# Modulation chunks: four summed by VectorE behind the first gates, four in the first FFN, eight left between the mixer's first steps

## What was changed

Chunks 8 to 11 are loaded in two pairs into tiles of their own (`ME`) while the first gates run. VectorE multiplies each of their eight 256-column parts by `silu(c)` of that part and adds them up, and TensorE sums over the partitions with one matmul against ones per pair, between the token chunks of the values. Chunks 20 to 23 are loaded one by one into one tile (`MLT`) during the first FFN and go the same way, a chunk every eight steps. The other eight stay on the old path: 12 and 13 now stand inside the first `gla_scores`, between the scores and the transposes, 14 behind it; 15 and 16 inside the second, 17 behind it; 18 and 19 further on.

```diff
-    nxt = 8
+    late = {11: (12, 13, 14), 13: (15, 16, 17), 16: (18,), 18: (19,)}
     for i in range(10, 22):
-        n = 2 if i < 14 else 1
-        plan += [("mod", nxt + z, 2048) for z in range(n)]
-        nxt += n
+        plan += [("mod", n, 2048) for n in late.get(i, ())]
         plan += [("win", 2 * i + z, 1024) for z in range(2)]
...
+        EARLY, LATE = (8, 10), (20, 21, 22, 23)
+        ME = {8: ph("ME0", 64, [P, 2, 2048]), 10: ph("ME1", 80, [P, 2, 2048])}
+        MA = Ring([ph(f"MA{i}", 60 + 2 * i, [P, 2, T]) for i in range(2)])
+        MLT = ph("MLT", 88, [P, 2048])
...
# TensorE
+            def early_rows(i, ring, n):
+                b, empty = bank(("modt", i), ("mod", i))
+                ma = ring.of(("ma", i))
+                pe.wait_ge(*at("ma", i))
+                pe.wait_ge(*empty)
+                e.matmul(b[:, 0:n], ONE, ma[:, :, :] if n > T else ma[:, :], start=True,
+                         stop=True).then_inc(*sig("modt", i))
...
                 token_chunk("win", 4 + c, ("vt", 1, c), ("vc", 1, c), HCH, HCL, at("hcl", 7))
+                early_rows(EARLY[c], MA, 2 * T)
...
-            def gla_scores(dr):
+            def gla_scores(dr, *between):
...
                 m.then_inc(*sig("gs", dr))
+                mods(*between)
                 for z in range(2):
                     b, empty = bank(("kt", dr, z), ("ktc", dr, z))
...
-            mods(8)
             plain("OG", 0, 10)
-            mods(9)
-            gla_scores(0)
-            mods(10)
+            gla_scores(0, 12, 13)
+            mods(14)
             gla_states(0)
-            mods(11)
             plain("OG", 1, 11)
             gla_out(0)
-            mods(12)
             plain("UU", 0, 12)
-            mods(13)
-            gla_scores(1)
-            mods(14)
+            gla_scores(1, 15, 16)
+            mods(17)
             gla_states(1)
-            mods(15)
             plain("UU", 1, 13)
-            mods(16)
             gla_out(1)
             plain("GA", 0, 14)
-            mods(17)
             plain("GA", 1, 15)
             mods(18)
             plain("GA", 2, 16)
...
+            plain("GA", 3, 17)
             mods(19)
-            plain("GA", 3, 17)
-            mods(20)
             plain("GB", 0, 18)
...
-            mods(21)
             plain("GB", 1, 19)
-            mods(22)
             plain("GB", 2, 20)
-            mods(23)
             plain("GB", 3, 21)
...
+                    if v == 0 and h and 18 <= p < UP and p % 8 == 2:      # first FFN
+                        early_rows(LATE[(p - 18) // 8], TA, T)
# VectorE
+            def early_sums(i, ring, src, came):
+                ma, before = ring.take(("ma", i), ("modt", i))
+                out_ = ma[:, :, :] if i in EARLY else ma[:, :]
...
+                for k in range(KD):
+                    c, s = slice(k * T, (k + 1) * T), SILC[:, k, 0:1] if i in EARLY else VEC[:, k:k + 1]
+                    w = src[:, :, c] if i in EARLY else src[:, c]
+                    if k == 0:
+                        e.tensor_scalar(out_, w, s, None, ALU.mult).then_inc(*sig("dve", "ma", i, k))
+                        continue
+                    dv.wait_ge(*at("dve", "ma", i, k - 1))
+                    m = e.scalar_tensor_tensor(out_, w, s, out_, ALU.mult, ALU.add)
+                    m.then_inc(*(sig("dve", "ma", i, k) if k < KD - 1 else sig("ma", i)))
+            def early_added(i):                     # waits for modt, adds the sums to the rows of the gate
...
+            for i in EARLY:                          # behind the gates of the context
+                early_sums(i, MA, ME[i], (s_early[i], 32))
...
             for c in range(2):
                 split_to("win", 4 + c)
+            for i in EARLY:
+                early_added(i)
...
             gla_inputs(0)
-            mods(8)
             gla_decays(0)
             plain(10)
-            mods(9)
+            mods(12, 13)
             gla_scores(0)
-            mods(10)
+            mods(14)
             gla_states(0)
-            mods(11)
...
-            mods(13)
+            mods(15, 16)
             gla_scores(1)
-            mods(14)
+            mods(17)
...
                     split(c0 + p + AHEAD)
+                    if v == 0 and 18 <= p < UP and p % 8 == 2:
+                        n = (p - 18) // 8
+                        early_sums(LATE[n], TA, MLT, (s_late, 16 * (n + 1)))
+                    if v == 0 and 24 <= p < UP + 8 and p % 8 == 0:
+                        early_added(LATE[(p - 24) // 8])
# the queue of loads (SyncE): early(0) behind weight 9, early(1) behind weight 14, late(n) behind weight 18 + 8 n of the FFN
```

More of the change, by code:

```diff
@@ L308, in build @@
         KD_ = at_("KD_", [P, 4, T], x_at + 12288)
-        RINGS = (SPH, SPL, TA, MR, BANK, QK, AB, LNB, SPB, AW, PX, PT, MX, RD, SL, GG, Y, XN, TN)
+        RINGS = (SPH, SPL, TA, MR, MA, BANK, QK, AB, LNB, SPB, AW, PX, PT, MX, RD, SL, GG, Y, XN, TN)
         MSC = 1.0 / 96 ** 0.5
@@ L345, in build @@
         s_row, s_pos, s_x, s_ct = sem("s_row"), sem("s_pos"), sem("s_xrow"), sem("s_ctrow")
+        s_early, s_late = {i: sem(f"s_early{i}") for i in EARLY}, sem("s_late")
         s_grow = [sem(f"s_grow{i}") for i in range(2)]
@@ L1175, in act_program @@
                 split_to("win", 4 + c)
+            ac.wait_ge(*at("ma", 10))
             for i in range(3):
@@ L1252, in act_program @@
             gla_exps(0)
-            split_to("mod", 8)
             gla_decays(0)
-            split_to("mod", 9)
             plain(OG, "OG", 0, 10, at("cx", 1))
             gla_scores(0)
-            split_to("mod", 11)
+            split_to("mod", 14)
             gla_logs(1)
@@ L1261, in act_program @@
             gla_exps(1)
-            split_to("mod", 12)
             gla_decays(1)
-            split_to("mod", 13)
             plain(UU, "UU", 0, 12)
@@ L1267, in act_program @@
             rows_in(1)
-            split_to("mod", 15)
+            split_to("mod", 17)
             plain(UU, "UU", 1, 13)
-            split_to("mod", 16)
             e.preload_act_table_set("gelu_and_others")
@@ L1287, in act_program @@
             plain(GA, "GA", 0, 14, at("ge", 1, 3), at("o", 1, 1))
-            split_to("mod", 17)
             plain(GA, "GA", 1, 15)
@@ L1292, in act_program @@
             plain(GA, "GA", 2, 16)
-            split_to("mod", 19)
             plain(GA, "GA", 3, 17)
@@ L1296, in act_program @@
             e.activation(AH[:, 0:4, :], OF[:, :, :], ACT.Copy).then_inc(*sig("act", "ah"))
-            split_to("mod", 20)
+            split_to("mod", 19)
             plain(GB, "GB", 0, 18)
-            split_to("mod", 21)
             plain(GB, "GB", 1, 19)
@@ L1302, in act_program @@
             e.activation(AH[:, 4:8, :], GU[:, :, :], ACT.Copy).then_inc(*sig("act", "bh"))
-            split_to("mod", 22)
             plain(GB, "GB", 2, 20)
@@ L1306, in act_program @@
             e.activation(GA[:, :, :], GA[:, :, :], ACT.Sigmoid).then_inc(*sig("act", "ga"))
-            split_to("mod", 23)
             plain(GB, "GB", 3, 21)
@@ L1738, in mods @@
                     split_to("mod", i)
+            def early_sums(i, ring, src, came):
+                ma, before = ring.take(("ma", i), ("modt", i))
+                out_ = ma[:, :, :] if i in EARLY else ma[:, :]
+                dv.wait_ge(*came)
+                dv.wait_ge(*at("act" if i in EARLY else "dve", "silc"))
+                dv.wait_ge(*after(before))
+                for k in range(KD):
[8 more added lines that the diff above has]
+            def early_added(i):
+                dv.wait_ge(*at("modt", i))
+                n, c0 = i // 4 // 3, i % 4 * T
+                c = slice(c0, c0 + (2 * T if i in EARLY else T))
+                dv.wait_ge(s_grow[n], 16)
+                e.tensor_tensor(GROW[n][:, c], BANK.of(("modt", i))[:, 0:c.stop - c0], GROW[n][:, c],
+                                ALU.add).then_inc(*sig("mod", i))
             def scale_of(name, dst, gcol, mcol, which, n):
@@ L1828, in dve_program @@
                 split(14 + src)
+            for i in EARLY:
+                early_sums(i, MA, ME[i], (s_early[i], 32))
+            e.tensor_copy(VEC[:, 0:KD], SILC[:, :, 0]).then_inc(*sig("dve", "silc"))
             for c in range(2):
                 split_to("win", 4 + c)
+            for i in EARLY:
+                early_added(i)
             dv.wait_ge(*at("act", "ln c"))
@@ L1996, in dve_program @@
                                        SG[:, 2 * z:2 * z + 2, :], ALU.mult, ALU.mult).then_inc(*sig("om", z))
-            mods(19)
             plain(17)
@@ L2001, in dve_program @@
                             ALU.subtract).then_inc(*sig("dve", "al"))
-            mods(20)
+            mods(19)
             plain(18)
@@ L2068, in updates @@
                 if b < 2:
-                    dv.wait_ge(*at("mod", 12 * b + 11))
+                    dv.wait_ge(*at("mod", 23 if b else 10))
                 for n in (1, 0):
```

(14 more changed lines are left out.)

## The program it belongs to

```python
mod = (silu(c) @ w_mod + b_mod).reshape(6, 1024)      # w_mod: 1024 x 6144
h  = modulate(rmsnorm(x, g_mix), mod[0], mod[1])
x  = x + mod[2] * token_mixers(h @ w_in, ...)          # gated scan, spatial gating, merged
h2 = modulate(rmsnorm(x, g_ffn), mod[3], mod[4])
x  = x + mod[5] * swiglu(h2, w_up, w_down)             # the first FFN
x  = rmsnorm(x, g_final)                               # then the second layer: four more FFNs, two attentions
```

## The kernel as it stood

| | |
|---|---|
| median of 3 runs | 1418.62 us (1418.57 to 1420.15) |
| the profiled execution, time / span | 1420.48 us / 1419.2 us |
| TensorE (PE) busy | 1393.1 us, 98% of the span |
| VectorE (DVE) busy | 893.6 us, 63% |
| ScalarE (ACT) busy | 759.4 us, 54% |
| chain that ended last | PE 92%, DVE 4%, ACT 2%, DMA 1%, issue 1% |
| DMA | 297.23 MB, mean 209 GB/s |
| `RAW<-in_mod` | 16 loads of 1024 KB, 6.6 us from issue to landing |

### Its profile

One profiled execution on the slowest core, in us unless ns is written; L12 is line 12 of the kernel. 1 busy time (PEld: TensorE's weight loads), 2 busy tenths in 40 slices (PEclk: granted clock), 3 DMA queues, 4 the chain that ended last, 5 costly groups with the idle time before them and its releaser, 6 DMA issues.

```text
span 1419.2 us, 19468 instructions
## 1 busy us (share of the span) xinstructions
PE 1393.1 (98%) x7822; PEld 1181.2 (83%) x7822; DVE 893.6 (63%) x1260; ACT 759.4 (54%) x1071; POOL 37.1 (3%) x72
## 2 busy tenths in 40 slices
PE   6999999999999999999999999999999999999998
PEld 5899889978888788888997888888888889888886
DVE  3628865876664766656575766667666475766653
ACT  4535354564444555546685645446555476755552
POOL 0000100000000000000141000000000000000000
PEclk9999999999999999999999999999999999999999
DMA  9537666558886578875534688866787652378872
GB/s 386 203 119 270 242 241 217 173 184 246 238 247 209 193 239 241 241 219 193 192 120 133 192 249 239 242 197 206 237 244 238 196 179 69 119 222 238 243 230 90
DMA packets 142235, 297.23 MB, mean 209 GB/s; under 512 B 65856, under 2 KB 80192, under 8 KB 138560
## 3 DMA queue, kind: packets, MB, share of 16 engines
q1 hardware_dynamic: 140128, 290.08, 64.2%
q10 hardware_dynamic: 2016, 5.90, 1.5%
HBM read 280.47 MB, written 15.47 MB: 209 GB/s over the span
## 4 chain that ended last, share of the span: by engine, by line
PE 92%; DVE 4%; ACT 2%; DMA 1%; issue 1%; SPq 0%; POOL 0%; ACTq 0%
PE PS L726 25%; PE PS L742 14%; PE PS L744 14%; PE PS L743 14%; PE PS L391 5%; PE PS L392 5%; PE PS L393 5%; PE PS L493 1%; PE PS L425 1%; DMA MC<-in_mod 1%; PE PS L426 1%; PE PS L427 1%; DVE WL L1693 1%; PE PS L993 1%; PE PS L712 1%
## 5 line engine op out<-in xcount | busy, mean ns | idle before, releaser
L1693 DVE TENSOR_TENSOR WL<-RAW,WH 128x1024 fp32r<-128x1024 f32 (+1 forms) x440 | 533.1, 1219 | 272.1 <-ACT WH L1093 271.4
L1093 ACT ACTIVATE WH<-RAW 128x1024 fp32r<-128x1024 f32 (+1 forms) x440 | 457.2, 1055 | 264.1 <-DMA RAW<-in_up 125.8
L742 PE MATMUL PS<-WH,XH 128*128 128x512 f32 (+1 forms) x928 | 363.3, 391 | 2.9 <-DVE XL L2142 2.2
L744 PE MATMUL PS<-WH,XL 128*128 128x512 f32 (+1 forms) x928 | 361.5, 390 | 0.0
L743 PE MATMUL PS<-WL,XH 128*128 128x512 f32 (+1 forms) x928 | 361.4, 389 | 0.0
L742 PEld LDWEIGHTS PS<-WH,XH 128*128 128x128 f32 x928 | 174.5, 188 | 42.3 <-DVE XL L2142 5.9
L744 PEld LDWEIGHTS PS<-WH,XL 128*128 128x128 f32 x928 | 174.6, 188 | 36.2
L743 PEld LDWEIGHTS PS<-WL,XH 128*128 128x128 f32 x928 | 174.5, 188 | 35.3
L726 PE MATMUL PS<-WH,GH 128*128 128x512 f32 x440 | 136.0, 390 | 0.0
L726 PE MATMUL PS<-WH,GL 128*128 128x512 f32 x440 | 135.6, 389 | 0.0
L726 PE MATMUL PS<-WL,GH 128*128 128x512 f32 x440 | 135.6, 389 | 0.0
(11 more groups left out here) (350 smaller groups left out, 1789.7 us busy)
## 6 DMA issues: line engine op xcount, KB each, us to landing
RAW<-in_up SPq DMA_DIRECT2D x220, 512.0 KB, 4.2
RAW<-in_down SPq DMA_DIRECT2D x110, 512.0 KB, 4.4
RAW<-in_win SPq DMA_DIRECT2D x36, 512.0 KB, 4.8
RAW<-in_mod SPq DMA_DIRECT2D x16, 1024.0 KB, 6.6
laid<-BT SPq DMA_DIRECT2D x55, 256.0 KB, 4.5
RG<-laid SPq DMA_DIRECT2D x55, 256.0 KB, 5.0
MC<-in_mod SPq DMA_DIRECT2D x8, 1024.0 KB, 11.2
RAW<-in_sbqk SPq DMA_DIRECT2D x16, 512.0 KB, 5.2
```

Source lines behind the costliest of these rows:

```text
L742: e.matmul(o_[:, 0:n], l, w[:, s], start=(k == 0), stop=False, skip_group_check=True)
L744: m = e.matmul(o_[:, 0:n], ll, w[:, s], start=False, stop=(k == KD - 1), skip_group_check=True)
L1093: e.activation(WH[s][:, 0:c], RAW[s][:, 0:c], ACT.Copy).then_inc(*sig("hi", j))
L1693: e.tensor_tensor(WL[s][:, 0:c], RAW[s][:, 0:c], WH[s][:, 0:c].bitcast(F32), ALU.subtract).then_inc(*sig("lo", j))
```

## Timing with the edit

New time over old: 1.0068, so slower.

The changed kernel takes 1429.93 us, the median of 4 runs (1426.49 to 1430.72), against 1418.62 us before: a ratio on record of 1.0068, with a 95% interval of 1.0056 to 1.0080 (the quotient of the two medians is its upper end).

A forecast was written before the change was run, and what follows sets the result against it. The prediction took TensorE to bound the kernel, so only its own work and waits count: 8 us saved against about 9.5 us of new waits, +1.5 us. It predicted 1420 us, with a range of 1413.5 to 1424.5.

The forecast's parts named there:

- Eight chunks less on TensorE, sums over the partitions added: -8 us: TensorE's queue: eight chunks of 1.5 us leave, 12 us; partition sums add about 4 us; without new waits -8 us.
- VectorE's sums behind the first gates cost nothing: Behind the gates: VectorE's new sums cost nothing, since it is busy for 1.22 of 20 us there.
- Four waits of 2.5 us for VectorE's copies, in the two directions of the gated scan, +9.5 us net: Mixer, both directions: 2.5 us of waiting ahead of the transposes and 2.5 us ahead of the states; about 9.5 us.
- The sum of these, +1.5 us, so 1420 us, since only TensorE's own work and its waits count: Whole kernel: about 9.5 us of waits against 8 us saved, +1.5 us, so 1420 us.
- the forecast's "no change": Whole kernel: 1420 us, no change that matters; chances: same 0.45, faster 0.25, slower 0.30.
- The strongest way to a slower end: 1426 us, if loads in the first FFN make the weight splits late: First FFN: loads and VectorE bursts make splits late, 1.5 us for each of four chunks: 1426 us; chance of slower 0.30.

## Review

### Why the prediction was wrong

The main cause of the slowdown is that TensorE waited 9.9 us, in four pieces, for VectorE's copies between the mixer's steps, and that its clock fell from 2.4 to 1.2 GHz behind these waits. The waits cost about what the sums save (8.3 us, from 1412.33 us without them to 1420.59 us with them at the full clock, against 8 us), so the loss that is left is the clock: about 9 us over the runs, and by estimate 6.8 us in the profiled execution, the shortest of the four.

- *Eight chunks less on TensorE, sums over the partitions added: -8 us.* Right. With VectorE's copies put ahead of its weight splits, and nothing else changed, the waits fall to 0.5 us and the kernel takes 1412.33 us, against 1420.28 us for the kernel before, timed beside it: 8 us less. With the eight chunks left on the old path put back in old places, and the sums kept, it takes 1411.97 us.
- *VectorE's sums behind the first gates cost nothing.* Nearly: TensorE waits 0.9 us once for the first of them.
- *Four waits of 2.5 us for VectorE's copies, in the two directions of the gated scan, +9.5 us net.* Right in place, cause and size: 3.03, 2.34, 2.16 and 2.35 us. In each direction the first copy stands behind two weight splits and the second behind a split that hangs on ScalarE.
- *The sum of these, +1.5 us, so 1420 us, since only TensorE's own work and its waits count.* This step failed, by a term that is missing. The sum took TensorE's work behind a wait at the price that it had in the kernel before. In the changed kernel the granted clock is 0.50 from 150 to 156 us and from 184 to 190 us, and the matmuls of the states there take 3.73 us instead of 2.05. With 3, 2, 2 and 2 matmuls put into the four waits, whose results are thrown away, the clock stays at 1.00 and the kernel takes 1420.59 us (1.0004 of before): the forecast's "no change" comes true when TensorE doesn't stand idle. In the profiled execution the sum closes with the missing term: 8 us saved, 9.3 us of waits more than before and 6.8 us of clock make, from 1418.62 us, about 1426.7 us, and 1426.49 us were measured.
- *The strongest way to a slower end: 1426 us, if loads in the first FFN make the weight splits late.* The wrong rival. The DMA share there did rise, from 0.83 to 0.93, with TensorE busy for 30.00 of 30 us. The slower end came from the stage where the waits had been forecast.

In the profiled execution VectorE adds the second direction's outputs at 200.28 us instead of 186.97, 13.3 us late. Of that 6.1 us are left at the end: behind this point TensorE has two chunks left instead of seven, and the four late sums. The other three executions had lower mean clocks (0.987 to 0.990 against 0.994) and took 3 to 4 us more; their stretches at half clock were not traced.

The Trainium skill says in "TensorE: Matmul & The Clock Gate", section "HAM oscillation", that a kernel whose matmuls come in bursts between waits for loads falls back to half clock and starts its next burst there. The trace agrees, with waits for another engine's copies in the place of loads: the clock is at 0.50 for six of six us behind the waits of 3.03 and 2.34 us. The waits in the page's example are longer, about 3 to 5 us.

### What to carry to other kernels

When work leaves the engine that sets the time, ask whether it was also the distance that another engine needed: here, with two chunks fewer ahead of the scores, TensorE came 3.03 us ahead of a copy that stood where it had always stood in VectorE's order (0.60 us before). Price waits of 2 to 3 us on TensorE that stand close together twice, by their length and by the work behind them at half clock; here the second was as large as the first. And put a small copy that TensorE waits for ahead of bulk work on its engine: with that order the same change is 0.6% faster than the kernel before instead of 0.7% slower.

### What the runs showed of the hardware that was not expected

In the trace of the changed kernel the clock fell behind each of two pairs of waits, 3.03 and 2.34 us, then 2.16 and 2.35 us, with 2.5 us of small matmuls between the two of a pair. A single wait of 1.76 us and, in the second direction, one of 1.10 us left the clock at 1.00 in the traced execution of the kernel with the new places and without VectorE's sums; four of its ten executions had a mean clock of 0.995 or 0.996 instead of 0.998 or 0.999 and took about 4 us longer, so such waits may bring the clock down too. Nine matmuls of 128x512 in fp32 with no use, put into the four waits of the changed kernel, left gaps of 0.4 us at most there and kept the clock at 1.00.
